# Decode gate in groups of 128 columns, sample tables issued earlier, and another rank order on VectorE, in a one-core hybrid decoder step

## The chip, the cores and the metric

One core of a Trainium2 chip runs the whole step. The metric is the device time of one launch in microseconds (us). The profile is one execution of the same program. Engines are named as the profile does: PE is TensorE, PEld its weight loads, DVE VectorE, ACT ScalarE, POOL GpSimd, SP SyncE; SPq and POOLq are the instruction queues of SyncE and GpSimd while they issue transfers. All matrices are float32.

## The reference, cut to what matters

One decoder layer is applied to a prompt of 512 tokens and to 8 decode samples of one token each. The tokens are normalised, projected by `w_in` (1024 x 3584, seven chunks of 512 columns: u, v and gate of branch A, q, k, v and gate of branch B), go through two branches, are gated, and are projected by `w_out` (1024 x 1024). The change touches branch B of the decode samples, a block-sparse attention over a paged cache of 4096 positions:

```python
k_full = cache_k[page_table[:, :own_first]].astype(f32).reshape(Bd, n_full, MOBA_BLOCK, H, D)
kmean = jnp.mean(k_full, axis=2)                      # 16 blocks of 256 positions per sample
gate = jnp.einsum('bhtd,bnhd->bhtn', qf, kmean)       # 8 heads x 16 blocks
_, sel = lax.top_k(gate, topk)                        # the 3 best blocks of each head
...
s = jnp.einsum('bhtd,bhtkd->bhtk', qf, kg.astype(f32)) * scale
scores.append(s - slopes * (tpos[None, None, :, None] - kpos).astype(f32))
p = jax.nn.softmax(jnp.concatenate(scores, axis=-1), axis=-1)
```

So for each sample all 16 key blocks (8.4 MB) are read to form the gate, while values are read only for the chosen blocks of each head.

## The kernel before, in words

**Order.** Every engine works through a list that `make_plan` writes before the kernel is built. It holds lanes per engine (for PE "gate score first turned attention side sample project", for DVE "first" and `DVE_LANES`, for SP "weights spread rows residual fetch gather", and a fictive lane Q for transfers), each step with an estimated duration and the steps it needs. The planner repeatedly takes the step that can start first; of several that can start now it takes the lane of the lowest rank number, which is its place in the string. The lists are fixed orders: an engine waits at a step that isn't ready, and everything behind it waits too. PE's quarter projections (`pj0`, `pj`, `op0`, `op`, 1.8 us each by the estimate) are what the small steps are fitted between. `PLAN_START` says from when each engine works by the plan.

**The decode samples.** For each sample b of 8: GpSimd issues 16 indirect loads of K blocks ("ld", L931), 512 KB each, into `K` with 18 slots, at most 5 ahead of what has landed. A load that reuses a slot waits until the selected keys of the earlier sample were multiplied (`s_ext`, `s_extp`). VectorE adds the two rows of each partition of a block ("ks", L744) into one of six slots of `ksum`. PE then sums over partitions by matmuls with the window `win`, which has a single column of ones ("gs", L1226): four key blocks are one group, each block has a column tile of 32 output rows, 512 moving columns, and group g adds into row g of each tile, so `GB` holds block 4g + j in row 32j + g. The first group of a sample waits for the product of the sample before (`s_gate`). VectorE's step "ga" (L1631 to L1659) multiplies `GB` by the q row of the sample that was broadcast to 128 partitions (`qb`), reduces over the 64 columns of each head (L1638), transposes (L1640), puts four pieces in one row per head (L1642, four copies), takes the top 8 and their indices and makes the selection in two forms. "ex" (L757, 16 of 24 products on VectorE, 8 on GpSimd) multiplies the selected keys by q; "pg" makes page numbers, on which value fetches wait (`s_sel`); "sr" (L1690) reduces the products to scores. The score lane is then a ping-pong of PE and VectorE: "bc" (bias), "mt" (maximum), "mb" (subtract, then exp on ScalarE), "pv0" and "pv1" (sum and values, L1251 and L1257). Value fetches (L728) are 48 transfers of 32 KB per sample, two thirds of them on SP.

**SyncE.** It loads the first weights, waits for x, loads weight chunk 1, the spatial weights and the small tables `gab`, `sgub`, `gain` (L789), then follows its list: rows out (L807 to L820), weight chunks (L825, chunk c when chunk c - 2 is used up), the q rows of all samples to memory (L833), and for each sample the broadcast of one q row to 128 partitions (`qb`, L841), for sample 0 after the stores of q have landed, otherwise after the selected keys of the sample before were multiplied. Behind the first of these `load_sample_tables` issues 20 small loads (L795 to L799) which the sample's branch A and the last steps need. `sumq` is slot 0 of `ksum`, `qs` holds the scaled q of the samples in four groups of 32 partitions.

**Prompt.** PE projects chunk after chunk (L1101), each of four token tiles as 8 matmuls of 128 x 512 per tile, the samples' columns of a chunk before the chunk's last tile ("spj", L1044: 8 x 4 matmuls of 128 columns in four column tiles), the prompt's own attention between them, and the output projection (L1210) at the end. A matmul of float32 has two records in the profile.

## Time and profile before

| | us |
|---|---|
| median of 3 runs | 418.33 |
| lowest and highest | 415.79, 429.66 |
| the profiled execution | 421.29 |
| span of its instructions | 419.5 |
| busy in it: PE, POOL, DVE, ACT | 390.1, 278.5, 263.2, 124.8 |
| mean granted clock of TensorE | 0.985 of full speed |

The span runs from the first to the last instruction; 1.8 us of the execution's own time lie around it. A busy matmul stream isn't necessarily at its peak, since ends of matmuls are modelled. "Idle before" is the time in which an engine had nothing running just before a group, with what ended most of it.

### The profile page before, as it was taken

Reading aid. Unit: us, or ns where it says so; the run is one execution under the profiler, and the core shown is the slowest. Engines: PE = TensorE matmul, PEld = TensorE weight load, DVE = VectorE, ACT = ScalarE, POOL = GpSimd, SP = SyncE. Lnnn points to the kernel's source line nnn. Section 1 sums busy time; section 2 is a strip of 40 time slices with the busy share of each in tenths; the row PEclk is TensorE's granted clock in tenths of the full one; section 3 lists DMA queues with packets and bytes.
Section 4 is the critical chain, followed back from the end, with each engine's and each line's share of the span. In section 5 each row is a group of like instructions: output and inputs, shape, how many; then the busy total and the mean of one; then the engine's idle time right before and its main releaser. Section 6 shows DMA issues by size and latency. Waiting matters only on the chain.

```text
span 419.5 us, 9227 instructions
## 1 busy us (share of the span) xinstructions
PE 390.1 (93%) x2790; PEld 183.9 (44%) x2790; DVE 263.2 (63%) x695; ACT 124.8 (30%) x279; POOL 278.5 (66%) x438
## 2 busy tenths in 40 slices
PE   7779996999999999999879999999898899989994
PEld 4534354334533454444534546345332454344451
DVE  1165495446944696459746996579656865694532
ACT  4211110000121436446634357546242012011020
POOL 6867764484668766757878777688768856675011
PEclk9999998999999999999989999999999899999998
DMA  8999389999599899977998199975999999925121
GB/s 274 368 395 375 123 268 381 336 287 284 198 352 361 189 354 345 333 185 270 292 316 241 34 367 344 308 155 155 337 367 328 318 380 397 198 63 108 67 99 53
DMA packets 78599, 111.22 MB, mean 265 GB/s; under 512 B 45744, under 2 KB 46896, under 8 KB 78552
## 3 DMA queue, kind: packets, MB, share of 16 engines
q0 software_dynamic: 22576, 71.45, 50.7%
q1 hardware_dynamic: 51992, 36.79, 31.3%
q10 hardware_dynamic: 3984, 2.41, 1.9%
q8 instruction: 22, 0.36, 0.4%
q14 instruction: 25, 0.20, 0.2%
HBM read 106.31 MB, written 4.29 MB: 264 GB/s over the span
## 4 chain that ended last, share of the span: by engine, by line
PE 18%; SPq 14%; DMA 7%; issue 7%; DVE 4%; POOL 3%; DVEq 1%; POOLq 0%; ACT 0%; ACTq 0%
PE PA L1210 14%; SPq L728 11%; DMA K<-in_cache_k,kidx 3%; DMA wbuf<-in_w_out 3%; DVE ksum L757 2%; DMA V<-in_cache_v 2%; POOL K L931 1%; SPq L724 1%; PE GB L1226 1%; PE SB L1044 1%; SPq L726 1%; PE SB L1196 1%; PE DC L1257 1%; POOL rstd L950 1%; POOL ksum L757 0%
## 5 line engine op out<-in xcount | busy, mean ns | idle before, releaser
L1101 PE MATMUL PA<-wbuf,hT 128*128 128x512 f32 x384 | 181.7, 611 | 1.2 <-DMA wbuf<-in_w_in 1.0
L931 POOL DMA_INDIRECT K<-in_cache_k,kidx x128 | 134.2, 1049 | 69.2 <-issue 36.4
L744 DVE TENSOR_TENSOR ksum<-K 128x512 f32<-128x512 f32 x128 | 86.2, 690 | 59.1 <-DMA K<-in_cache_k,kidx 52.6
L1101 PEld LDWEIGHTS PA<-wbuf,hT 128*128 128x128 f32 x384 | 69.2, 193 | 76.8 <-issue 74.2
L728 POOL DMA_DIRECT2D V<-in_cache_v x128 | 76.4, 599 | 16.8 <-issue 11.0
L1210 PE MATMUL PA<-wbuf,hT 128*128 128x512 f32 x128 | 59.2, 604 | 0.1
L757 DVE TENSOR_TENSOR ksum<-K,qb 128x128 f32<-128x128 f32 x128 | 41.1, 394 | 1.6 <-DVE selT L1658 1.3
L757 POOL TENSOR_TENSOR ksum<-K,qb 128x128 f32<-128x128 f32 x64 | 30.4, 507 | 12.2 <-DVE selT L1658 11.1
L1226 PE MATMUL GB<-ksum,win 128*32 128x512 f32 x256 | 34.1, 604 | 4.8 <-DVE ksum L744 4.8
L1210 PEld LDWEIGHTS PA<-wbuf,hT 128*128 128x128 f32 x128 | 22.9, 189 | 25.7 <-issue 25.2
L1101 PE MATMUL PA<-hT,wbuf 128*128 128x512 f32 x64 | 29.0, 599 | 0.0
L1690 DVE TENSOR_REDUCE sc<-ksum 128x48 f32<-128x3072 f32 x8 | 26.6, 3327 | 0.0
L1044 PE MATMUL SB<-wbuf,hTs 128*32 128x128 f32 x576 | 19.3, 289 | 6.3 <-DMA wbuf<-in_w_in 6.1
L1393 ACT ACTIVATE pr<-pr,smin 128x128 f32<-128x128 f32 (+3 forms) x32 | 17.7, 555 | 22.9 <-DVE smin L1580 22.8
L1359 ACT ACT_TABLE_LOAD x13 | 16.7, 1283 | 21.8 <-PE PA L1101 21.7
L947 POOL TENSOR_TENSOR rstd<-msum,nhalf 128x1 f32<-128x1 f32 x6 | 3.3, 550 | 27.6 <-DVE msum L1612 14.7
L1044 PEld LDWEIGHTS SB<-wbuf,hTs 128*32 128x32 f32 x576 | 16.4, 116 | 10.3 <-DMA wbuf<-in_w_in 5.0
L1402 ACT COPY pT<-SB 128x128 f32<-128x128 f32 (+3 forms) x32 | 12.6, 427 | 23.3 <-PE SB L1164 21.9
L1101 PEld LDWEIGHTS PA<-hT,wbuf 128*128 128x128 f32 x64 | 11.6, 190 | 13.7 <-issue 13.6
L1580 DVE CUSTOM_DVE_ANT_0 pr<-alibi,SB 128x128 f32<-128x128 f32 (+3 forms) x32 | 14.3, 484 | 4.4 <-PE SB L1155 4.3
L1257 PE MATMUL DC<-V,pex 128*32 128x64 f32 x768 | 13.9, 220 | 3.2 <-DMA V<-in_cache_v 3.2
L1305 ACT ACTIVATE junk<-PA 128x512 bf16<-128x512 f32 x8 | 4.8, 598 | 39.7 <-PE PA L1210 39.7
(226 smaller groups left out, 371.9 us busy)
## 6 DMA issues: line engine op xcount, KB each, us to landing
wbuf<-in_w_in SPq DMA_DIRECT2D x6, 2048.0 KB, 10.8
V<-in_cache_v SPq DMA_DIRECT2D x240, 32.0 KB
V<-in_cache_v POOLq DMA_DIRECT2D x128, 32.0 KB, 6.4
wbuf<-in_w_out SPq DMA_DIRECT2D x2, 2048.0 KB, 21.6
wbuf<-in_w_in SPq DMA_DIRECT2D x4, 512.0 KB, 10.3
K<-in_cache_k,kidx POOLq DMA_INDIRECT x128, 8.0
qb<-q_rows SPq DMA_DIRECT2D x8, 256.0 KB
v<-in_x_prompt ACTq DMA_DIRECT2D x2, 512.0 KB, 9.6
```

Of the source, the lines that this page charges most:

```text
L728: eng.dma_start(V[j * ROWS:(j + 1) * ROWS, x * TOP + k, :, :], v_pages[bass.ds(page, 1), :, :, HEAD[x] * HD:(HEAD[x] + 1) * HD] .rearrange ...
L744: eng.tensor_tensor(ksum[:, n % SUMS, :], K[:, at, 0, :], K[:, at, 1, :], ALU.add).then_inc(s_dsum, 1)
L757: last = eng.tensor_tensor(kq[:, x * TOP + k, :, :], K[:, bass.ds(n, 1), :, col:col + HD].rearrange("p a r d -> p (a r) d"), qb[:, col:col ...
L931: pool.indirect_dma_start(K[:, m % SLOTS, :, :].rearrange("p r w -> p (r w)"), None, k_rows, bass.IndirectOffsetOnAxis(ap=kidx[:, b, n:n + ...
L1044: last = pe.matmul(bank[32 * j:32 * j + 32, 0:P], src[:, kc, :], w[:, kc, j * P:(j + 1) * P], start=(kc == kcs[0]), stop=(kc == kcs[-1]), ...
L1101: last = pe.matmul(bank[:, :], lhs, rhs, start=(kc == 0), stop=(kc == KC - 1))
L1210: last = pe.matmul(bank[:, :], hT[:, kc, t * P:(t + 1) * P], wbuf[:, c % 2, kc, :], start=(kc == 0), stop=(kc == KC - 1))
L1226: last = pe.matmul(GB[32 * j:32 * j + 32, :], win[:, 31 - g:63 - g], ksum[:, (4 * g + j) % SUMS, :], start=(g == 0), stop=(g == G - 1), ti ...
L1257: last = pe.matmul(DC[32 * j:32 * j + 32, hh * HD:(hh + 1) * HD], pex[:, h, i, r:r + 1].broadcast_to([P, 32]), V[:, h * TOP + i, r, :], st ...
L1359: act.activation(dst, bank, fn, scale=sc_).then_inc(pa_free[n % 2], 1)
L1393: act.activation(pr[:, hh, 0:(i + 1) * P], pr[:, hh, 0:(i + 1) * P], ACT.Exp, bias=smin[:, hh:hh + 1], scale=-1.0, accum_out=ssum[:, 2 * p ...
L1690: dve.tensor_reduce(sc[:, :, :, :].rearrange("p h k r -> p (h k) r"), kq[:, :, :, :], AX.X, ALU.add).then_inc(s_scr, 1)
```

## The change

Three things are done. (1) The gate's sums are made in groups of 128 columns: for each key block four matmuls of 128 columns go to the four column tiles, so `GB` holds block n in row n of each tile, and tile j holds columns 128j to 128j + 127; the groups are 4, 4, 4, 2 and 2 blocks, and samples use the halves of `GB` in turn, so the wait is for the gate product of two samples back. The q row comes in the same form, by four loads to 32 partitions each (`qg`, in `qs`), ahead of `qb`; the gate waits for `qg`, the selected products wait for `qb`. The gate's product has 128 columns, the reduce is four instructions of 32 partitions, and the copies go. SyncE's q step waits for the gate product of the sample before, for sample 0 for the last reader of `qs`. (2) `load_sample_tables()` is called before SyncE's list. (3) In `DVE_LANES` "score" goes ahead of "gate sample". Four of the plan's numbers change with these.

```diff
+BATCHES = [(0, 4), (4, 8), (8, 12), (12, 14), (14, 16)]
...
+def batch_of(n):
+    return [lo <= n < hi for lo, hi in BATCHES].index(True)
...
-            add("SP", "spread", ("qb", 0), 4.0, ("SP", ("qst",)))
+            add("SP", "spread", ("qb", 0), 3.0, ("SP", ("qst",)))
...
             if n >= SUMS:
-                deps.append(("PE", ("gs", b, (n - SUMS) // 4)))
+                deps.append(("PE", ("gs", b, batch_of(n - SUMS))))
...
-        for g in range(G):
-            late = [("DVE", ("ks", b, n)) for n in range(4 * g, 4 * g + 4)]
-            add("PE", "gate", ("gs", b, g), 1.0, *late, *([("DVE", ("ga", b - 1))] if b else []))
+        for g, (lo, hi) in enumerate(BATCHES):
+            late = [("DVE", ("ks", b, n)) for n in range(lo, hi)]
+            add("PE", "gate", ("gs", b, g), 0.25 * (hi - lo), *late, *([("DVE", ("ga", b - 2))] if b >= 2 else []))
...
-        add("DVE", "gate", ("ga", b), 3.3, ("PE", ("gs", b, G - 1)), ("SP", ("qb", b)), *used)
+        add("DVE", "gate", ("ga", b), 2.8, ("PE", ("gs", b, len(BATCHES) - 1)), ("SP", ("qb", b)), *used)
...
-PLAN_START = {"PE": 4.5, "ACT": 3.5, "DVE": 1.0, "POOL": 8.4, "SP": 20.0, "Q": 12.0}
+PLAN_START = {"PE": 4.5, "ACT": 3.5, "DVE": 1.0, "POOL": 8.4, "SP": 28.0, "Q": 12.0}
...
-DVE_LANES = "attention groups norm out scale gate sample score tail"
+DVE_LANES = "attention groups norm out scale score gate sample tail"
...
-        sumq = ksum[:, 0, :]
+        sumq = ksum[:, 0, 0:P]
+        qg = qs[:, :]
...
             if n >= SUMS:
-                eng.wait_ge(s_gs, G * b + (n - SUMS) // 4 + 1)
+                eng.wait_ge(s_gs, len(BATCHES) * b + batch_of(n - SUMS) + 1)
...
         def multiply_selected(eng, b, which, name):
+            eng.wait_ge(s_qb, 16 * (b + 1))
...
+            load_sample_tables()
             for s in PLAN["SP"]:
...
+                    sp.wait_ge(*((s_gate, b) if b else (s_snr, 1)))
+                    for j in range(G):
+                        sp.dma_start(qg[32 * j:32 * j + 32, :],
+                                     q_rows[b:b + 1, j * P:(j + 1) * P].broadcast_to([32, P])).then_inc(s_qg, 16)
                     sp.dma_start(qb[:, :], q_rows[b:b + 1, :].broadcast_to([P, W])).then_inc(s_qb, 16)
-                    if b == 0:
-                        load_sample_tables()
...
-                    pe.wait_ge(s_dsum, NB * b + 4 * g + 4)
+                    lo, hi = BATCHES[g]
+                    pe.wait_ge(s_dsum, NB * b + hi)
...
-                    if g == 0 and b >= 1:
-                        pe.wait_ge(s_gate, b)
-                    for j in range(4):
-                        last = pe.matmul(GB[32 * j:32 * j + 32, :], win[:, 31 - g:63 - g],
-                                         ksum[:, (4 * g + j) % SUMS, :], start=(g == 0), stop=(g == G - 1),
-                                         tile_position=(0, 32 * j))
+                    if g == 0 and b >= 2:
+                        pe.wait_ge(s_gate, b - 1)
+                    for n in range(lo, hi):
+                        for j in range(G):
+                            last = pe.matmul(GB[32 * j:32 * j + 32, (b % 2) * P:(b % 2 + 1) * P], win[:, 31 - n:63 - n],
+                                             ksum[:, n % SUMS, j * P:(j + 1) * P], start=(n == 0), stop=(n == NB - 1),
+                                             tile_position=(0, 32 * j))
...
-                    dve.wait_ge(s_gs, G * (b + 1))
-                    dve.wait_ge(s_qb, 16 * (b + 1))
-                    dve.tensor_tensor(sumq, GB[:, :], qb[:, :], ALU.mult).then_inc(s_gate, 1)
+                    dve.wait_ge(s_gs, len(BATCHES) * (b + 1))
+                    dve.wait_ge(s_qg, 16 * G * (b + 1))
+                    dve.tensor_tensor(sumq, GB[:, (b % 2) * P:(b % 2 + 1) * P], qg, ALU.mult).then_inc(s_gate, 1)
...
-                    link(dve.tensor_reduce(g128[:, 0:H].rearrange("p (x j) -> p j x", x=2),
-                                           sumq.rearrange("p (j x d) -> p j x d", j=G, x=2), AX.X, ALU.add))
-                    link(dve.transpose(gT[:, :], g128[:, :]))
-                    for j in range(4):
-                        last = dve.tensor_copy(g16[:, :, j], gT[32 * j:32 * j + H, 0:G])
+                    for j in range(G):
+                        last = dve.tensor_reduce(g128[0:32, j:H:G], sumq[32 * j:32 * j + 32, :].rearrange("p (x d) -> p x d", x=2),
+                                                 AX.X, ALU.add)
                     link(last)
-                    gates = g16[:, :, :].rearrange("h g j -> h (g j)")
+                    link(dve.transpose(gT[0:32, :], g128[0:32, :]))
+                    gates = gT[0:H, 0:NB]
```

## Rows read from the trace of the kernel before

**Rows 1.** The page: busy time of the engines, and two lines of the 40 slices

```profile
PE 390.1 (93%) x2790; PEld 183.9 (44%) x2790; DVE 263.2 (63%) x695; ACT 124.8 (30%) x279; POOL 278.5 (66%) x438
...
PEclk9999998999999999999989999999999899999998
DMA  8999389999599899977998199975999999925121
```

**Rows 2.** Waits of PE: waited for, us in total, times, longest

```profile
PE SB L1044 <- DMA wbuf<-in_w_in: 6.1, 3, 3.5
PE GB L1226 <- DVE ksum L744: 4.8, 4, 1.7
PE DC L1257 <- DMA V<-in_cache_v: 3.2, 2, 2.5
```

**Rows 3.** Windows: PE, PEld, DVE, ACT, POOL busy (x), PEclk, DMA share, GB/s

```profile
60.00:70.00 10.00, 6.52 (x34) 2.97 (x36) 7.73 (x13) 0.00 (x0) 5.64 (x7) 0.94 1.03 383
70.00:80.00 10.00, 10.00 (x77) 5.21 (x70) 3.30 (x9) 0.61 (x2) 4.92 (x5) 0.89 1.07 350
```

**Rows 4.** Timeline of PE, first and last long wait, a projection, chain's end

```profile
69.08 3.43 PE L1044 MATMUL SB<-wbuf,hTs 128*32 128x128 f32 x64 [3.48 <-DMA wbuf<-in_w_in]
...
373.51 0.21 PE L1251 MATMUL DC<-psm,one 128*32 128x2 f32 x5 [2.04 <-issue]
...
405.80 1.95 PE L1044 MATMUL SB<-wbuf,hTs 128*32 128x128 f32 x64
...
413.57 0.60 ACT junk L1305
```

**Rows 5.** Timeline of SyncE's queue, 17 to 59 us

```profile
17.98 13.18 SPq L789 DMA_DIRECT2D sgub<-in_sgu_b  x1
31.20 3.84 SPq L789 DMA_DIRECT2D gain<-in_sgu_gain  x1
...
36.92 1.35 SPq L833 DMA_DIRECT2D q_rows<-qs  x4
46.13 0.34 SPq L841 DMA_DIRECT2D qb<-q_rows  x1
46.52 0.43 SPq L795 DMA_DIRECT2D gains<-in_sgu_gain  x1
...
56.46 0.67 SPq L799 DMA_DIRECT2D xs<-in_x_sample  x1
...
58.21 0.39 SPq L825 DMA_DIRECT2D wbuf<-in_w_in  x1
```

**Rows 6.** Gate of sample 0, key load after it, all gates, a 128-column group

```profile
49.49 0.69 DVE L1634 TENSOR_TENSOR ksum<-GB,qb 128x512 f32<-128x512 f32 x1 [3.24 <-PE GB L1226]
50.22 0.69 DVE L1638 TENSOR_REDUCE g<-ksum 128x8 f32<-128x512 f32 x1
...
51.18 0.89 DVE L1642 COPY g<-gT 8x4 f32<-8x4 f32 x4
52.11 0.17 DVE L1645 MAX8 top<-g 8x8 f32<-8x16 f32 x1
...
59.74 0.98 POOL L931 DMA_INDIRECT K<-in_cache_k,kidx  x1 [1.87 <-DVE ksum L757]
...
L1634 DVE TENSOR_TENSOR ksum<-GB,qb x8: 691/692/692, 49.5 to 365.2; 128x512 f32<-128x512 f32 x8
...
L1527 DVE SCALAR_TENSOR_TENSOR vn<-vn,rstd,gain 128x128 f32<-128x128 f32 x16 | 4.5, 347 | 1.6 <-POOL rstd L950 1.5
```

**Rows 7.** The gate's matmuls: busy, mean ns; weight loads: min/median/max ns

```profile
L1226 PE MATMUL GB<-ksum,win 128*32 128x512 f32 x256 | 34.1, 604 | 4.8 <-DVE ksum L744 4.8
...
L1226 PEld LDWEIGHTS GB<-ksum,win x256: 105/108/110, 28.1 to 364.1; 128*32 128x32 f32 x128
```

**Rows 8.** Timeline of SyncE's queue, 307 to 325 us

```profile
307.45 17.02 SPq L728 DMA_DIRECT2D V<-in_cache_v  x12
324.56 0.54 SPq L825 DMA_DIRECT2D wbuf<-in_w_out  x1
```

More of the change, by code:

```diff
@@ L506, in hymba_kernel @@
         iota16 = sb("iota16", [H, NB])
-        g16 = sb("g16", [H, G, 4])
         top8 = sb("top8", [H, 8])
@@ L602, in hymba_kernel @@
         s_qb = sem("q_row_spread")
+        s_qg = sem("q_row_spread_by_groups")
         s_yas = sem("yas_ready")
```

## The prediction, made before the changed kernel was run

> **What bounds the kernel now.** I read first the page's busy shares and slices [rows 1]. TensorE is busy for 390.1 of 419.5 us. No other engine is above 66%, but the DMA engines show 9 in most slices up to slice 35, with troughs of 1 and 2 between: two resources are nearly full, and the transfers have gaps. Then I read who kept TensorE waiting [rows 2]. The largest entries are weight chunks (6.1 in three waits, the longest 3.5), the decode sums (4.8) and decode values (3.2); two single waits of 2 us follow. In order of time the waits after 30 us are 3.48, 0.57, 1.10, 2.12, 0.30, 0.73, 1.71, 0.85, 2.50, 0.19 and 2.04: eleven, 15.6 us; the first and the last stand in [rows 4]. Third, the windows of 10 us with a granted clock below 1 [rows 3]: 0.94 and 0.89 from 60 to 80 us; the same pattern is at 210 (0.83) and at 320 and 330 (0.91, 0.92). The first two lose (0.06 + 0.11) x 10 = 1.7 us, 210 to 220 loses 0.17 x 10 and 320 to 340 the same: three falls, 5.1 us, each right after a TensorE wait (the page's clock slices show them in slices 7, 21 and 32). So what a change can give is 15.6 + 5.1 = 20.7 us if TensorE's work stays as it is; the head (7.7 us of waits) and the tail (413.6 to 419.5) are out of its reach. A faster decode chain gives nothing by itself: in the last stage the last sample's last projection is at 405.80 and a finished prompt projection still follows until 413.57 [rows 4].
>
> **The largest wait.** At 65.6 TensorE finishes what it has and sits until 69.08 for weight chunk 2; it then runs 64 records of the sample's projection in 3.43 us where the same group takes 1.95 at full clock [rows 4], so for part of them the lower of the two levels (1.2 and 2.4 GHz) was granted. Why was the chunk late? SyncE's own queue tells [rows 5]: a 13.18 us stall issuing sgub, a 3.84 us gain, the q rows out at 36.92 to 38.27, their landing awaited until 46.13, qb out, then the samples' tables from 46.52 to 57.13, two row stores, and only at 58.21 the load of chunk 2, 10.9 us ahead of its landing. The projection of chunk 0 that frees its buffer had ended at 55.16.
>
> **Part 1: tables ahead of the plan.** Twenty DMAs (46.52 to 57.13, 10.6 us) move to right behind gain, which ends at 35.04. They then end at 45.7, if they stall no more than now. The chunk 2 load can go out as its buffer comes free, at 55.2 in place of 58.21. Its transfer ran beside the key loads that restart at 59.74 [rows 6]; issued 3 us earlier, and with the keys restarting later (below), it lands at 66 at the latest and, alone, by about 61. The 3.48 us go, and the clock fall behind them (1.7): -5.2, bounds that and 0, if the chunk lands as late as now. Behind the projection stands the first sample's maximum, whose input was done at 66.6, so at most 1 us can take the wait's place. The price is on the q path: the four q stores, behind the tables, go out at 45.7 to 47.1, or 1.8 later if the k rows (1.38) and a row tile (0.37) keep their place ahead. Landing took 7.8 us behind gain's data and the keys; now the keys of sample 0 have landed, so I take 2.5 (bounds 1 and 7.8). Then four qg loads: 4 x 0.43 = 1.7 to issue, and a landing of at most 3.4 (qb went out at 46.13 and was used at 49.49). The first gate starts at 53.5 to 55 where it started at 49.49 [rows 5, 6]: 4 to 5 us late. The gate is shorter (part 2), so the keys of sample 1 restart 3 to 4 us late. TensorE has prompt projections to do and doesn't notice; the transfers have only exchanged their order, chunk 2 ahead of the keys. Net on the path: 0, bounds -2 and +4.
>
> **Part 2: gate by 128-column groups.** On TensorE a sample now has 16 matmuls of 512 columns (32 records) in 4 groups, afterwards 64 of 128 columns (128 records) in 5 groups. Nothing in the kernel is that gate, but the sample's projection has its exact form: 128x32 weights, 128 moving columns, four column tiles in turn. 64 records take 1.95 us [rows 4], the present group of 8 records 1.07 (34.1 / 32) [rows 7], 1.00 of it before the next work starts. So 128 records are 2 x 1.9 = 3.8 us, plus 0.06 for each group's start, against 4 x 1.0: +0.1 us per sample, +0.9 in all. Bounds: -1 and the loads fully exposed (last rival). The last group holds two key blocks, 0.54 us for 1.0.
> On VectorE the gate's chain from 49.49 to the maximum at 52.11 is 2.62 us: product 0.69, reduce 0.69, transpose 0.21, four copies 0.89, and links [rows 6]. Afterwards: a product of 128 columns 0.30; four reduces of 32 partitions, each 0.29 alone, and overlapped as other 128-column instructions are (16 of 347 ns in 4.5 us, 0.28 each, so 0.07 overlap), 0.95 to 1.1; transpose 0.21; no copies; with links 1.6. That is -1.0 per sample (bounds -1.3 and -0.4). With the shorter last group, the turn from the last key to the next key load is 1.5 us shorter, seven times: the last gate, at 365.2 after seven periods of 45.1 [rows 6], comes up to 10 us earlier, less the 4 of part 1.
> What that is worth on TensorE: the three waits for decode sums after 30 us (1.10, 1.71, 0.85 = 3.7) shrink, but the order of TensorE's work is planned again with the new costs and 8 more entries, so I take half, -1.8 (bounds -3.7 and +2), and half of one more clock fall, -0.9.
> On SyncE each sample has four more issues, 4 x 0.43 = 1.7 us, right behind the product of the selected keys and ahead of its value fetches. SyncE issued twelve value fetches without a break from 307.45 to 324.47, and the w_out load behind them at 324.56 [rows 8]. The 64 KB more per sample are under 1% of its traffic (8.4 MB of keys). I put +1.0 on TensorE's waits for values, bounds 0 and three stages at loaded rates (third rival). The new waits (the bank's half free two samples back, the gate's product before the q load, qb before the selected products) are met long before, except at sample 0, counted above.
>
> **Part 3: VectorE's ranks.** Score steps (0.15 to 0.27 us each, eight or so per sample) go ahead of key sums of 0.69. They cost nothing new; a key sum is late by under 0.8 us, and only one of the last two of a sample passes that on. It can shorten the 2.12 and the 2.04 us waits; they sit in a planned order, so I take 0, bounds -4 and +1.
>
> **Sum.** -5.2 + 0.9 - 1.8 - 0.9 + 1.0 = -6.0 us. The profiled execution took 421.3 (span 419.5 and 1.8 around it), which would become 415.3. The median of the runs is 418.3, 3 less, with 415.8 the fastest; the same 6.0 from the median gives 412.3, with a range of its own of 408 to 417.
>
> **Rivals.** *The waits move* (0.26). The order is planned anew by estimates that miss by some us; a new wait of 2 to 3 us with a clock fall of 1.7 can stand where the old one stood. For: eleven waits in 390 us without one cause. Against: the 3.48 had a plain cause that goes. -5.2 + 4.2: 417.3.
> *Most mid-run waits go* (0.19). Earlier keys, shorter gates and quicker softmax steps let all but 4 us of waits and one fall go: 15.6 - 4 + 3.4 = 15, less 0.9 and 1: -13, 405.3. For: all transfers but the first chunks are issued behind the decode chain. Against: the values' waits (5.3) hang on SyncE, which gets more to do.
> *SyncE becomes the bound from sample 5 on* (0.06), the case that ends slower. Under load an issue took 17.02 / 12 = 1.42 us [rows 8], so four more cost 5.7 per sample, and TensorE waits for values and w_out directly there. Three samples: +17, less the 6 gained: +11, 429. It decides once SyncE has no idle time ahead of a sample's fetches; against it, these are 12 of 240 fetches, and the new loads go out before a sample's fetches, not among them.
> *The added weight loads are exposed* (0.04). A load takes 108 ns [rows 7]; if one in four were not hidden, 768 more x 27 ns = 20.7 us, less 6: 433. Against: 64 such loads with their matmuls took 1.95 us [rows 4], 30 ns a pair, which is the streaming alone. The Trainium skill, "TensorE: Matmul & The Clock Gate", section "The mechanism" of its part on packing, says that weight loads overlap with running matmuls only when the row group differs, and here all four column tiles have the same rows. By that rule the loads would show; the trace does not agree, so the case has little chance.
>
> **How the numbers follow.** Likeliest 0.45 at 412.3, then 0.26, 0.19, 0.06, 0.04. The range of 8 in 10 reaches from 404 (inside the second rival) to 420 (above the first). Faster by over 2%, which is below 410.0: the second rival, 0.19, and a quarter of the likeliest, 0.11. Slower by over 2%, above 426.7: 0.10, the last two. 2% is about what a measurement of this kernel tells from no change. Same: 0.60.
>
> **What would show it.** Right: no TensorE wait at chunk 2's sample projection and no clock fall near 70 us; SyncE's tables ending at 46 and the chunk 2 load at 55; the first gate at 53 to 55; gate from product to maximum in 1.6 us; 1,024 records at the gate's matmul line in 30 to 34 us of busy time; the last gate near 358 to 362; TensorE busy still about 390. Wrong: a new wait of over 2 us in TensorE's list, tables that stall SyncE as sgub did (then q is 10 us late), or value waits above 6 us.

## The result and the profile after

The changed kernel takes 434.09 us (median of 4 runs, 429.64 to 437.93) beside 419.98 for the kernel before on the same chip: 1.030 of its time, 95% interval 1.017 to 1.044. It is slower, by an interval that begins a little below 2%; 412.3 was forecast, and the range ended at 420. Ratios, here and below, compare the runs in the faster of the two states that executions of this program show, medians and ranges are of all runs, and the two profiled executions of this section were both slow ones. The profiled execution took 437.93 us with a span of 435.6 (before 421.29 and 419.5).

The page of the changed kernel, busy times and two slice lines, for [rows 1]:

```profile
PE 395.6 (91%) x3558; PEld 205.1 (47%) x3558; DVE 257.2 (59%) x687; ACT 121.0 (28%) x276; POOL 278.1 (64%) x438
...
PEclk9999997999999989999999999999998979999998
DMA  8999397999799899997997599929999999825121
```

VectorE has 6 us less to do and TensorE 5.5 more; nothing of the 16 us is work of another engine. The waits of TensorE, for [rows 2], and the windows with a low clock, for [rows 3] (columns as there):

```profile
PE GB L1239 <- DVE ksum L751: 8.0, 7, 2.2
PE DC L1246 <- DVE spread L1685: 6.4, 1, 6.4
PE SB L1055 <- DMA wbuf<-in_w_out: 5.8, 1, 5.8
PE SB L1055 <- DMA wbuf<-in_w_in: 2.5, 2, 1.5
PE DC L1270 <- DMA V<-in_cache_v: 2.5, 1, 2.5
```

```profile
60.00:70.00 10.00, 3.59 (x8) 1.74 (x8) 8.96 (x30) 0.00 (x0) 5.70 (x10) 0.74 0.71 248
70.00:80.00 10.00, 9.89 (x112) 5.24 (x111) 7.42 (x16) 0.61 (x2) 5.85 (x6) 0.92 1.01 324
330.00:340.00 10.00, 7.54 (x61) 3.55 (x60) 9.85 (x25) 1.51 (x4) 7.25 (x14) 0.83 1.05 276
340.00:350.00 10.00, 4.92 (x67) 2.25 (x65) 3.97 (x10) 0.21 (x1) 5.84 (x7) 0.90 1.06 357
350.00:360.00 10.00, 9.30 (x90) 6.16 (x91) 3.58 (x10) 3.09 (x6) 4.13 (x6) 0.76 1.05 352
```

A window not shown, 160 to 170, has 0.83. The 3.5 us wait for weight chunk 2 is gone as forecast, and the window in which it stood is worse: TensorE is busy for 3.59 of 10 us. Two waits of 6.4 and 5.8 us are new, and those for the decode sums have grown from 4.8 to 8.0. Summed in order of time, TensorE's waits after 30 us are 26.4 us where they were 15.6. The granted clock stood at the lower level for 20.5 us ahead of 410 us (10.2 before), but part of that lies in the waits themselves: TensorE was busy at that level for 13.9 us (9.9 before), worked out from the starts and ends in the trace, which loses 7.0 us in place of 5.0. The gate's matmuls are 2.2 us more (below). 10.8 + 2.0 + 2.2 = 15.0, against 16.1 of span.

TensorE at the two new waits, and at the projection where [rows 4] has the old one:

```profile
68.12 0.59 PE L1246 MATMUL DC<-spread,one 8*128 8x24 f32 x2 [6.41 <-DVE spread L1685]
...
74.08 1.95 PE L1055 MATMUL SB<-wbuf,hTs 128*32 128x128 f32 x64
...
350.70 1.93 PE L1055 MATMUL SB<-wbuf,hTs 128*32 128x128 f32 x32 [5.78 <-DMA wbuf<-in_w_out]
```

SyncE's queue, for [rows 5] and [rows 8]:

```profile
17.62 14.06 SPq L797 DMA_DIRECT2D sgub<-in_sgu_b  x1
31.72 4.65 SPq L797 DMA_DIRECT2D gain<-in_sgu_gain  x1
...
47.56 0.68 SPq L807 DMA_DIRECT2D xs<-in_x_sample  x1
48.29 1.47 SPq L820 DMA_DIRECT2D out<-ks  x4
49.80 1.31 SPq L842 DMA_DIRECT2D q_rows<-qs  x4
52.05 1.70 SPq L852 DMA_DIRECT2D qs<-q_rows  x4
53.79 0.43 SPq L854 DMA_DIRECT2D qb<-q_rows  x1
...
55.79 0.92 SPq L834 DMA_DIRECT2D wbuf<-in_w_in  x1
```

```profile
321.66 2.21 SPq L871 DMA_DIRECT2D qT<-in_x_prompt  x2
...
325.89 2.76 SPq L735 DMA_DIRECT2D V<-in_cache_v  x4
328.75 0.53 SPq L834 DMA_DIRECT2D wbuf<-in_w_out  x1
```

The tables end at 48.24 instead of 45.7: `gain` before them was out 1.3 us later than in the kernel before, and one table took 1.64 us to issue. The landing of the q stores took 1 us instead of 2.5, so the q row loads go out at 52.05. Chunk 2 goes out at 55.79, 0.6 late. At the other end w_out goes out at 328.75 (before 324.56), and it took 21.9 us to land, where it took about 12 (TensorE's first use of it in the kernel before is at 336.3).

The first gate, the key load behind it, and the gate's groups of instructions, for [rows 6] and [rows 7]:

```profile
58.18 0.29 DVE L1647 TENSOR_TENSOR ksum<-GB,qs 128x128 f32<-128x128 f32 x1 [11.15 <-DMA qs<-q_rows]
58.50 1.15 DVE L1652 TENSOR_REDUCE g<-ksum 32x2 f32<-32x128 f32 x4
59.92 0.17 DVE L1657 MAX8 top<-gT 8x8 f32<-8x16 f32 x1
...
67.54 0.98 POOL L942 DMA_INDIRECT K<-in_cache_k,kidx  x1 [1.87 <-DVE ksum L765]
```

```profile
L1647 DVE TENSOR_TENSOR ksum<-GB,qs x8: 281/290/292, 58.2 to 381.7; 128x128 f32<-128x128 f32 x8
...
L1239 PE MATMUL GB<-ksum,win 128*32 128x128 f32 x1024 | 36.3, 276 | 8.0 <-DVE ksum L751 8.0
```

The gate's own costs are nearly right: 1.74 us from product to maximum (1.6 forecast), 36.3 us for the 1,024 records (30 to 34 forecast). But the first gate is at 58.18, not at 53.5 to 55, and the last at 381.7, not at 358 to 362.

### The profile page after: what moved, and what is told of

Same layout as the page of the kernel before. It is cut to its first block and busy times, and to the rows that moved or that the text cites. A ratio compares the mean times of both kernels' runs of the same rounds, so it can differ in the third digit from the quotient of the medians.

```text
span 435.6 us, 10793 instructions
## 1 busy us (share of the span) xinstructions
PE 395.6 (91%) x3558; PEld 205.1 (47%) x3558; DVE 257.2 (59%) x687; ACT 121.0 (28%) x276; POOL 278.1 (64%) x438
## 5 line engine op out<-in xcount | busy, mean ns | idle before, releaser
L942 POOL DMA_INDIRECT K<-in_cache_k,kidx x128 | 132.8, 1037 | 79.8 <-issue 42.2
L1239 PE MATMUL GB<-ksum,win 128*32 128x128 f32 x1024 | 36.3, 276 | 8.0 <-DVE ksum L751 8.0
L765 POOL TENSOR_TENSOR ksum<-K,qb 128x128 f32<-128x128 f32 x64 | 32.4, 537 | 16.2 <-issue 9.0
L1239 PEld LDWEIGHTS GB<-ksum,win 128*32 128x32 f32 x1024 | 25.5, 109 | 35.2 <-DVE ksum L751 23.8
L765 DVE TENSOR_TENSOR ksum<-K,qb 128x128 f32<-128x128 f32 x128 | 38.4, 371 | 2.6 <-DVE selT L1670 1.9
L1112 PE MATMUL PA<-hT,wbuf 128*128 128x512 f32 x64 | 30.8, 627 | 0.0
L1112 PEld LDWEIGHTS PA<-hT,wbuf 128*128 128x128 f32 x64 | 12.1, 200 | 13.2 <-issue 13.1
L1415 ACT COPY pT<-SB 128x128 f32<-128x128 f32 (+3 forms) x32 | 12.3, 426 | 17.4 <-PE SB L1175 17.1
## 6 DMA issues: line engine op xcount, KB each, us to landing
wbuf<-in_w_out SPq DMA_DIRECT2D x2, 2048.0 KB, 21.9
```

What stands on the lines that cost most here:

```text
L765: last = eng.tensor_tensor(kq[:, x * TOP + k, :, :], K[:, bass.ds(n, 1), :, col:col + HD].rearrange("p a r d -> p (a r) d"), qb[:, col:col ...
L942: pool.indirect_dma_start(K[:, m % SLOTS, :, :].rearrange("p r w -> p (r w)"), None, k_rows, bass.IndirectOffsetOnAxis(ap=kidx[:, b, n:n + ...
L1112: last = pe.matmul(bank[:, :], lhs, rhs, start=(kc == 0), stop=(kc == KC - 1))
L1239: last = pe.matmul(GB[32 * j:32 * j + 32, (b % 2) * P:(b % 2 + 1) * P], win[:, 31 - n:63 - n], ksum[:, n % SUMS, j * P:(j + 1) * P], start ...
```

## The experiments

Two things were to be told apart at first: what each part does alone, and whether the single waits of the trace are the cause. Each expectation stands in the words in which it was written ahead of its run; its letters (A, B, O, M and so on) are theories that it defines. Ratios are to the kernel before on the same chip, with 95% intervals.

### Each part alone

Part 1 alone (tables first):

```diff
+            load_sample_tables()
             for s in PLAN["SP"]:
...
-                    if b == 0:
-                        load_sample_tables()
```

> The kernel before with part 1 alone (tables ahead of SyncE's list, the plan's SyncE start at 28, q step costed 3.0). Theory A (the slow-down is part 1: q reaches the gate 8.7 us late, 58.2 instead of 49.5, TensorE's first bias step sits in wait, and the whole key stream stays late): +8 to +14 us over before, first gate at 57 to 59, keys of sample 1 restart at 66 to 68. Theory B (the 128-column gate costs it, through four more q loads per sample and more records): within 3 us of before. Theory C (any new plan moves the time by some per cent): between -5 and +10, without the pattern of A.

Measured: 1.002 (0.998 to 1.006), which is theory B.

```profile
53.92 0.69 DVE L1633 TENSOR_TENSOR ksum<-GB,qb 128x512 f32<-128x512 f32 x1 [7.38 <-DMA qb<-q_rows]
```

```profile
64.56 0.37 PE L1232 MATMUL DC<-spread,one 8*128 8x24 f32 x2 [1.44 <-DVE spread L1672]
...
70.97 0.27 PE L1237 MATMUL DC<-ident,mx 128*8 128x128 f32 x1 [2.24 <-DVE mx L1703]
```

The first lines are VectorE's first gate and TensorE's timeline of this kernel. With `qb` alone in the old form the gate is at 53.92, inside the forecast. Chunk 2 no longer waits, and 1.44 + 2.24 us of waits for the first sample's scores have taken its place. The step of the prediction that allowed them "at most 1 us" was wrong already here: part 1 is worth nothing.

Part 2 alone (the gate and q loads as in the diff, tables and ranks as before):

```diff
+                    for j in range(G):
+                        sp.dma_start(qg[32 * j:32 * j + 32, :],
...
+                    for n in range(lo, hi):
+                        for j in range(G):
+                            last = pe.matmul(GB[32 * j:32 * j + 32, (b % 2) * P:(b % 2 + 1) * P], win[:, 31 - n:63 - n],
```

> The kernel before with part 2 alone (gate by 128-column groups, its q loads and waits; tables where they were, VectorE's ranks as before). A: first gate at 50 to 53, -4 to +2 us against before. B: +6 to +14. C: anything from -6 to +8.

Measured: 440.07 us median (432.5 to 442.78), beside 423.02 for the kernel before (418.12 to 427.64). No ratio with an interval is on record; it is at the far side of B.

```profile
79.90 3.64 PE L1056 MATMUL SB<-wbuf,hTs 128*32 128x128 f32 x64 [12.12 <-DMA wbuf<-in_w_in]
```

This is TensorE at chunk 2, whose load goes out at 61.69, behind the keys' restart at 60.26, and lands 18.2 us later; before it took 10.9.

Part 3 alone:

```diff
-DVE_LANES = "attention groups norm out scale gate sample score tail"
+DVE_LANES = "attention groups norm out scale score gate sample tail"
```

> The kernel before with part 3 alone (score ahead of gate and sample in VectorE's lanes). A and B: within 3 us of before. C: up to 6 us either way, with waits of TensorE at other places than before's.

Measured: 1.002 (0.997 to 1.007). The ranks cost nothing, as forecast.

The changed kernel with part 1 undone:

```diff
-            load_sample_tables()
             for s in PLAN["SP"]:
...
+                    if b == 0:
+                        load_sample_tables()
```

> The changed kernel without part 1 (tables behind the first q broadcast again, SyncE start 20). A: 8 to 14 us less than the changed kernel's 434, so 418 to 424, first gate at 50 to 53 and no wait of over 2 us at the first bias step. B: still 428 to 434. C: between, with a large wait elsewhere.

Measured: 1.029 (1.020 to 1.038), with a wait of 9.68 us for chunk 2 at 77.51 and no late q. The first theory (part 1, which makes q late, is the cause) fell: with it and without it the kernel is equally slow. What is common to both is the new gate with the order made for it.

### Repairs of the waits that the trace shows

The tables go behind the load of chunk 3, so that they are ahead of neither q nor chunk 2; in the kernel before and in the changed kernel:

```diff
                     sp.dma_start(wbuf[:, c % 2, :, :], w_src(c)).then_inc(s_w[c % 2], 16)
+                    if c == 3:
+                        load_sample_tables()
```

> The kernel before with the sample tables issued behind the load of weight chunk 3 (SyncE idle there from 96 to 105), q step costed 3.0. Theory B1 (the start is decided by when chunk 2's load goes out relative to the restart of the key loads: packets of both share the transfer engines in turn, so 3 us later out means 7 or more later landed): chunk 2 out by 56, landed before 66, no wait and no fall of the clock there, 3 to 6 us faster than before. Theory B2 (the start doesn't matter, the loss is spread over all samples by the gate's form): within 2 us of before.

> The changed kernel with the tables behind the load of weight chunk 3 and SyncE's plan start at 20 as before the change. B1: first gate at 50 to 52, no wait of over 2 us before 100 us, 8 to 12 us less than the changed kernel, so a ratio to before of 0.995 to 1.01. B2: the ratio stays at 1.025 to 1.035.

Measured: before with late tables 1.0015 (0.997 to 1.007), with 0.93 us of the chunk 2 wait left, so B1's 3 to 6 us didn't come; the changed kernel 1.011 (1.000 to 1.023), between B1 and B2. Its profiled execution, the slowest of its four (439.12; the others took 423.24 to 429.52), has a wait of 5.84 us for chunk 4 at 159.52 with the clock at the lower level for 10.2 us, and one of 7.46 us for w_out.

w_out ahead of the residual's loads in SyncE's list:

```diff
+    PLAN["SP"].remove(("res",))
+    PLAN["SP"].insert(PLAN["SP"].index(("wl", 7)) + 1, ("res",))
```

> The changed kernel with one step of SyncE's list moved: the residual's 2.5 MB go out behind the first w_out chunk, not ahead of it. Theory R (the 5.8 us wait for w_out at 350 is the 2.5 MB ahead of it in the same queue): w_out lands by 342, that wait goes, 4 to 8 us less than the changed kernel (ratio to before 1.015 to 1.02), unless the residual becomes the late one. Rival (the decode chain sets the end, the last gate at 381 and 54 us behind it): no change, ratio 1.03.

Measured: 1.0115 (1.006 to 1.017), better than expected; by the medians of all runs it is 1.020. The wait for w_out is gone, and 3.31 us for decode sums stand 7 us later:

```profile
339.61 1.08 PE L1057 MATMUL SB<-wbuf,hTs 128*32 128x128 f32 x32
...
346.89 1.94 PE L1241 MATMUL GB<-ksum,win 128*32 128x128 f32 x32 [3.31 <-DVE ksum L753]
```

The first bias step of TensorE moved back in its list, to two places ahead of the sample's maximum:

```diff
+    PLAN["PE"].remove(("bc", 0))
+    PLAN["PE"].insert(PLAN["PE"].index(("mt", 0)) - 1, ("bc", 0))
```

> The changed kernel with one step of TensorE's list moved: the first bias step (bc 0) behind two more quarter projections. Theory S (the 6.4 us wait at 61.7 is TensorE standing at a step whose input is late while projections are ready behind it): the wait shrinks to 2 to 3 us, 3 to 6 us less than the changed kernel (ratio to before 1.015 to 1.02). Rival (the late key stream sets the time, and TensorE's stand there is free): ratio 1.03.

Measured: 1.019 (1.005 to 1.034), with waits of 3.77 and 1.46 us in place of 6.41. The intervals of this run and of late tables in the changed kernel overlap with the changed kernel's own, 1.017 to 1.044, so neither gain is shown. Late tables and w_out first together:

> The changed kernel with both moves: tables behind the load of weight chunk 3, and the first w_out chunk ahead of the residual. If the two losses found so far (start, and w_out behind 2.5 MB) are the whole, the ratio to before is 0.99 to 1.00; each alone gave 1.011. If they share one cause (TensorE late by the plan's new order), 1.005 to 1.012.

Measured: 1.026 (1.017 to 1.036), worse than both bounds of the expectation. The two repairs, 1.011 each, aren't additive; a wait of 7.26 us for chunk 4 stands in this trace too.

### Order against mechanism

The new gate with the whole order and the four groups of before, once with the tables where they were and once with late tables; and the old gate (512 columns) with the changed kernel's order, five groups and early tables (the first cut is against the changed kernel, the second against the kernel before):

```diff
-BATCHES = [(0, 4), (4, 8), (8, 12), (12, 14), (14, 16)]
+BATCHES = [(0, 4), (4, 8), (8, 12), (12, 16)]
...
```

```diff
+                    for n in range(lo, hi):
+                        j, r = n % 4, n // 4
+                        last = pe.matmul(GB[32 * j:32 * j + 32, :], win[:, 31 - r:63 - r],
+                                         ksum[:, n % SUMS, :], start=(r == 0), stop=(r == G - 1),
```

> The new gate mechanism (128-column matmuls, the q row in four loads, halves of the bank, short VectorE steps) in exactly the order that the kernel before has on every engine: four groups of four blocks, its plan, its ranks, its place of the tables. Theory O (the loss is the new order): ratio 0.99 to 1.00. Theory M (the mechanism itself: four more loads per sample ahead of the value fetches, and late chunk 2): ratio 1.015 to 1.03, with chunk 2's load out at 60 or later and a wait of over 6 us for it.

> The one before with the tables behind the load of weight chunk 3, so that chunk 2's load isn't held. O: 0.985 to 1.00, the same as with the tables in place. M with the start as the whole loss: 0.985 to 1.00, but at least 0.015 below the run with the tables in place. M with a loss in every sample: 1.01 or more.

> The mirror: the gate as before (512-column matmuls, one q broadcast, four copies) in the order of the changed kernel: its plan with five groups per sample, its ranks, its tables ahead of the list. O: ratio 1.02 to 1.04, with w_out behind the residual and a wait of 4 to 8 us for it. M: 0.995 to 1.01.

Measured: 1.028 (1.018 to 1.038), 1.037 (1.027 to 1.047) and 1.024 (1.015 to 1.034). Each costs by itself. The new gate is slow in an order that was made for the old one, and the new order is slow with the old gate; the expectations had set these two against each other, and both came. With late tables chunk 2 isn't waited for, and the time isn't less. The wait for w_out that was to mark the new order is not in the trace of the third; its largest are 4.07 us at the first bias step and 3.58 us for values.

Then the waits for chunk 4 and chunk 2 were put beside two starts: that of the chunk's load and that of the keys' restart.

| kernel | chunk | load out | keys restart | wait of TensorE |
|---|---|---|---|---|
| before | 4 | 145.22 | 150.05 | 0.57 |
| changed | 4 | 150.29 | 153.78 | 0.98 |
| new gate, old order | 4 | 151.41 | 154.20 | 2.47 |
| changed, tables late | 4 | 147.73 | 147.79 | 5.84 |
| the same, w_out first | 4 | 148.17 | 147.92 | 7.26 |
| new gate, old order, tables late | 4 | 145.39 | 145.54 | 6.94 |
| before | 2 | 58.21 | 59.74 | 3.48 |
| new gate, old order | 2 | 60.39 | 60.50 | 5.45 |
| part 1 undone | 2 | 60.25 | 59.26 | 9.68 |
| part 2 alone | 2 | 61.69 | 60.26 | 12.12 |

With a head start of about 3 us or more the wait is at most 2.5 us, without one it is 5 to 12 us. In the transfer records of the new gate in the old order with late tables, a chunk that is alone gets about 400 packets of 2,048 bytes in 2 us; beside keys it gets about 141, and the keys 127 packets of 4,096 bytes. The numbers of packets are nearly equal, so that the keys take nearly two thirds of the bytes.

The slower landing isn't the whole wait. At chunk 2 it is most of it: 12.3, 17.3 and 18.2 us from load to landing in the last three rows, 10.9 in the kernel before. At chunk 4 the three long waits have landings of 11.8 to 13.1 us beside 9.2 to 10.6 in the three rows above them, 1 to 4 us more, and in the same three TensorE came to the chunk 5.0 to 6.0 us after its load went out, where it came 7.2 to 9.6 us after it in the others. There a load that is late for TensorE counts as much as the collision.

So the keys were held until the chunk has landed, in three kernels (the cut is of the first two, for chunk 4; the third, the kernel before with late tables, has `(1, 2)` and `16 * 1`, for chunk 2):

```diff
+                    if (b, n) == (3, 2):
+                        pool.wait_ge(s_w[0], 16 * 2)
                     load_k(NB * b + n)
```

> The new gate in the old order with the tables late, and one wait more: GpSimd's first key load after the restart for sample 3 waits until weight chunk 4 has landed. Theory N (the restarted keys take two thirds of the engines from the chunk: 4096-byte packets against 2048-byte ones, in turn): the chunk lands by 152, TensorE's wait of 6.9 us and the clock's fall at 152 go, 6 to 11 us less than the same kernel without the hold (1.037), so a ratio of 1.010 to 1.022. Rival (the transfers' total bounds this stretch and holding the keys only moves the lack to them): 1.03 to 1.04, with later decode sums waited for instead.

> The changed kernel with its tables late, its first w_out chunk ahead of the residual, and keys of sample 3 held for chunk 4. N: 6 to 11 us less than without the hold (1.026), a ratio of 1.00 to 1.012. Rival: 1.02 to 1.03.

> The kernel before with the tables late, and the keys of sample 1 held until chunk 2 has landed. There the chunk is out 5 us ahead of the restart, so the hold is short: N: within 0.5 per cent of before. Rival (any hold of the keys is paid in full, 1 us of hold is 1 us of time): 1.005 to 1.01.

Measured: 1.030 (1.019 to 1.041) for the new gate in the old order, where 1.037 was without; 1.026 (1.016 to 1.036) for the changed kernel with all three repairs; 1.008 (1.002 to 1.014) for the kernel before with late tables (1.0015 without the hold). All three are where the rival had them.

```profile
153.14 2.91 PE L1058 MATMUL SB<-wbuf,hTs 128*32 128x128 f32 x64 [3.21 <-DMA wbuf<-in_w_in]
```

```profile
74.20 1.91 PE L1228 MATMUL GB<-ksum,win 128*32 128x512 f32 x8 [4.63 <-DVE ksum L744]
```

The first line is of the first of the three kernels, where 6.94 has become 3.21 and the waits for sums went from 10.0 to 11.6 us; the second of the third, where the hold costs a wait of 4.63 us for sums. In both, what was held was waited for. Taking the collision away by holding the keys brings back nothing that the intervals show, so it isn't the root by itself.

### The four loads on SyncE

What makes chunks late for their head start is SyncE's list. The last three kernels take the new gate's costs apart. The first is the new gate in the old order with late tables, with ScalarE issuing the four q row loads of samples 1 to 7:

```diff
-                    sp.wait_ge(*((s_gate, b) if b else (s_snr, 1)))
-                    for j in range(G):
...
                     act.activation(pex[:, :, :, :], sc[:, :, :, :], ACT.Exp).then_inc(s_pex, 1)
+                    if s[1] < B - 1:
...
+                        for j in range(G):
+                            act.dma_start(qg[32 * j:32 * j + 32, :],
+                                          q_rows[s[1] + 1:s[1] + 2, j * P:(j + 1) * P].broadcast_to([32, P])).then_inc(s_qg, 16)
```

> The kernel of the run with the new gate, before's order and late tables (1.037 of before's time), with one thing moved: the four 128-column loads of the q row of samples 1 to 7 are issued by ScalarE, behind its step that serves the score's exponentials of the sample before, instead of by SyncE ahead of the row broadcast. Theory that SyncE's time for these issues (5.7 us per sample under load) makes its later fetches late: ratio falls by 0.01 or more, to 1.015 to 1.027, and the w_out load goes out 3 to 6 us earlier. Rival, that the cost is the shorter gate's keys that now run beside weight chunk 4 and before the last samples' values: 1.03 to 1.04 as before, the wait of 6.9 us at the sample's projection of chunk 4 stays at 5 to 8 us, with its clock fall.

Measured: 1.002 (0.995 to 1.010), where the kernel with them on SyncE had 1.037. (All ten runs, 419.95 to 432.96, have a median 0.9% above that of the thirteen of before.) The wait for chunk 4 fell from 6.94 (first line, loads on SyncE) to 2.29 (second, on ScalarE):

```profile
157.35 3.64 PE L1056 MATMUL SB<-wbuf,hTs 128*32 128x128 f32 x64 [6.94 <-DMA wbuf<-in_w_in]
...
151.94 2.72 PE L1057 MATMUL SB<-wbuf,hTs 128*32 128x128 f32 x64 [2.29 <-DMA wbuf<-in_w_in]
```

The two queues of SyncE, first with the loads on it, then without:

```profile
145.39 0.46 SPq L833 DMA_DIRECT2D wbuf<-in_w_in  x1
145.96 1.90 SPq L853 DMA_DIRECT2D qs<-q_rows  x4
147.90 0.44 SPq L855 DMA_DIRECT2D qb<-q_rows  x1
...
149.13 0.65 SPq L735 DMA_DIRECT2D V<-in_cache_v  x1
```

```profile
141.73 0.47 SPq L833 DMA_DIRECT2D wbuf<-in_w_in  x1
145.10 0.33 SPq L856 DMA_DIRECT2D qb<-q_rows  x1
...
147.07 0.64 SPq L735 DMA_DIRECT2D V<-in_cache_v  x1
```

The keys restart at the same time in both (145.54 and 145.35). The chunk goes out 3.7 us earlier without the loads, since SyncE ends the fetches and stores of the sample before earlier: first value fetches of samples 0 and 1 at 60.67 and 105.55, with the loads at 62.81 and 110.28. The profiled executions (spans 430.8 and 422.1) differ by less than the ratios do: TensorE's waits after 30 us are 23.5 and 16.7, and 4.7 of these 6.8 us are the wait for chunk 4. No wait for values over 0.6 us stands in the trace with the loads, so a late value fetch is not what TensorE waited for there; the late chunk is. My expectation had the sign of this theory, but put it at 1.015 to 1.027, and w_out went out 6.6 us earlier, not 3 to 6. It also set the collision at chunk 4 against the theory as its rival, where it is one chain: SyncE late, chunk late, collision.

The second is the kernel before with the four loads added and read by nothing:

```diff
+                    for j in range(G):
+                        if b:
+                            sp.wait_ge(s_qg, 16 * G * b)
+                        sp.dma_start(qs[32 * j:32 * j + 32, :],
+                                     q_rows[b:b + 1, j * P:(j + 1) * P].broadcast_to([32, P])).then_inc(s_qg, 16)
                     sp.dma_start(qb[:, :], q_rows[b:b + 1, :].broadcast_to([P, W])).then_inc(s_qb, 16)
```

> The kernel before, with nothing but four more loads of 128 columns of the q row per sample on SyncE ahead of the row broadcast (into qs, which nothing reads any more; the gate is before's). It doubles the suspected cost alone. Theory that these 28 later loads and the 4 first ones are a good part of what the new gate costs without its benefit: chunk 2 goes out at 60 us or later instead of 58.2, and the ratio is 1.01 to 1.02. Rival, that the loads hide in SyncE's idle time and the transfers: ratio 0.997 to 1.004, chunk 4 out within 1 us of 145.2.

Measured: 1.018 (1.000 to 1.035), as the theory had it, with an interval whose lower end just reaches 1. Neither mark was met: chunk 2 went out at 58.57 (not at 60 or later) and chunk 4 at 143.94: not the chunks but the sums now wait.

```profile
PE GB L1235 <- DVE ksum L745: 11.9, 8, 3.5
```

The third is the kernel before with two of four groups of each gate in pieces of 128 columns:

```diff
+                    for c, w in ((0, W),) if g in (0, G - 1) else tuple((c * P, P) for c in range(4)):
...
+                            last = pe.matmul(GB[32 * j:32 * j + 32, c:c + w], win[:, 31 - g:63 - g],
+                                             ksum[:, (4 * g + j) % SUMS, c:c + w], start=(g == 0), stop=(g == G - 1),
```

> The kernel before, with the second and third of the four groups of each sample's gate cut in pieces of 128 columns (64 of the 128 matmuls become 256, 640 records in all instead of 256); the sums, the banks and all waits are the same. Theory that the added records and weight loads cost only what the changed kernel's own line says (36.3 us for 1,024 records against 34.1 for 256, so 1.1 us for half): the line's busy time is 34.5 to 36 us and the ratio 0.997 to 1.005. Rival, that weight loads are exposed in every such group (my last rival of the prediction, half of its 20.7 us): line at 42 us or more, ratio 1.01 to 1.025.

Measured: 1.011 (0.997 to 1.025), which tells neither; the line of the page does:

```profile
L1227 PE MATMUL GB<-ksum,win 128*32 128x128 f32 (+1 forms) x640 | 34.3, 341 | 5.9 <-DVE ksum L744 5.9
```

34.3 us of busy time for 640 records, where 256 took 34.1 [rows 7]: the added weight loads aren't exposed (the rival wanted 42), and its profiled span is 419.9.

### What the loads do in a sample

The time from the selection (VectorE's last instruction for it, the cast of the page words) to SyncE's first value fetch, by sample, worked out from the starts in each trace:

| kernel | from sample 0 to 6, us |
|---|---|
| before | 1.1, 0.9, 1.1, 1.1, 1.1, 1.1, 1.5 |
| part 1 alone | 1.1, 0.9, 1.1, 1.1, 1.1, 1.1, 1.9 |
| old gate, changed order | 1.6, 0.9, 1.1, 1.1, 1.1, 1.1, 1.5 |
| half the gate in pieces | 1.1, 0.9, 1.1, 1.1, 1.1, 1.1, 1.1 |
| new gate, loads on ScalarE | 1.1, 1.4, 1.1, 1.1, 2.0, 1.1, 1.1 |
| before with four more loads | 2.1, 2.9, 3.1, 2.7, 2.1, 3.0, 2.1 |
| new gate, old order, tables late | 2.1, 6.5, 2.9, 2.1, 3.5, 3.0, 2.9 |
| changed | 2.6, 1.9, 2.1, 3.0, 4.3, 2.4, 3.2 |

The three kernels of this table with the loads on SyncE are later by 1 us or more at nearly every sample (0.6 the least; 5.6 once, where the late tables stand ahead of the loads); of the 28 times of the other changed ones one is over 0.6 late. In four kernels that aren't in the table, part 1 undone and the three with w_out first, the time of sample 6 is 1.1, not late, so the lag isn't the same in every order. The rows for sample 2, of before and of the changed kernel:

```profile
150.69 0.14 DVE L1676 CAST selw<-vals 8x6 int32<-8x6 f32 x1
151.77 0.64 SPq L728 DMA_DIRECT2D V<-in_cache_v  x1
```

```profile
153.53 1.73 SPq L852 DMA_DIRECT2D qs<-q_rows  x4
154.42 0.14 DVE L1688 CAST selw<-vals 8x6 int32<-8x6 f32 x1
155.30 0.42 SPq L854 DMA_DIRECT2D qb<-q_rows  x1
156.50 0.64 SPq L735 DMA_DIRECT2D V<-in_cache_v  x1
```

The step waits until the selected keys were multiplied, and the selection is cast 0.9 us after that (q row out at 149.80 in the kernel before, loads from 153.53 in the changed one). The single `qb` of before is out in 0.33 us and in time; five issues in its place, 2.2 us, are not.

## Why the prediction was wrong, point by point

**SyncE's four loads: +1.0 (the step that failed).** The price of the issues was right (1.7 forecast; 1.70 to 1.91 measured, once 2.65). What failed is that only TensorE's waits for values were charged with them, and the reason given against the rival, that "the new loads go out before a sample's fetches, not among them". The loads are let go when the selected keys are multiplied, and the fetches behind them by the selection, which is ready 0.9 us later; the loads take longer than that, so the first fetch of nearly every sample goes out late. The delay passes to the stores, the weight chunks and the next row, and at chunk 2 or 4 it makes the chunk late for TensorE and decides who goes first on the transfers. In the new gate in the old order with late tables it costs 3.5% (about 14 us) by the run with the loads on ScalarE against the one with them on SyncE (0.022 to 0.047 by the two intervals; 0.024 by the medians of all runs; 8.7 us by the two profiled executions), and 1.8% (7.5 us, interval 0 to 3.5%) by the run that adds them to before. The rival "SyncE becomes the bound", 429 us with a chance of 0.06, came nearest (1.026 of before by its own working, 1.030 measured). Its place was wrong: not from sample 5 on but from the first one, and 1.7 to 2.7 us per sample rather than 5.7.

**Part 1: -5.2, with "net 0" for the late q.** The wait for chunk 2 went as forecast. The tables ended 2.5 us later than allowed (48.24 for 45.7), and the four loads took 4.4 us to land after the last was out, so the first gate was 8.7 us late in place of 4 to 5. "TensorE has prompt projections to do and doesn't notice" was the error: its list has the first sample's bias step at a place that it reached at 61.7, and it sat there 6.41 us, while no other step may pass. In the run with part 1 alone, where the gate was 4.4 us late, the waits were 1.44 + 2.24. The old gate with the changed order had a 4.07 us wait at that step and costs 2.4%, though its fetches aren't late. There the selection of sample 0 is 8 us late (68.2 for 60.1), and the last samples' are still 6 to 9 late (335.1 for 329.5, 380.3 for 371.3). That the late start is the cause of the whole 2.4% is what I think, not shown: with part 1 alone 4 us of lateness had vanished by the second sample (109.3 for 109.1).

**The shorter gate: -1.0 per sample, then -1.8 and -0.9 on TensorE.** VectorE's part came as worked out. The rest didn't come: the waits for sums rose from 4.8 to 8.0 with more time at the lower clock, and the last gate was 16.5 us later, not up to 10 earlier less 4. The step "the turn ... is 1.5 us shorter, seven times" treated the decode samples as bound by the gate. The DMA share is 1.01 to 1.07 in all but one of the windows shown here and in [rows 3]; that earlier keys go onto transfers that are full is how I read this, not shown by a run of its own. Even with the loads off SyncE (1.002) the shorter gate brought nothing that can be measured.

**"The transfers have only exchanged their order."** That was right for chunk 2 in the changed kernel, and it is at work in the waits of 5 to 12 us in six of the kernels, as most of them at chunk 2 and in part at chunk 4. An order isn't free when 0.2 us decides: the keys restart on VectorE's and GpSimd's word, the chunk on SyncE's. My sum had no term for this, nor for a chunk that goes out late for TensorE.

**w_out.** That wait was in no forecast. The residual's loads (3.5 us of issues) and four value fetches stood ahead of it in the new order, and its landing took 21.9 us among the value fetches, obs stores and keys. Putting it first moved the wait to the sums.

**TensorE's records: +0.9 for 2.2 measured,** with the loads hidden. The changed kernel's weight loads have 25.5 us of busy time within 36.3, and the run with half the gate in pieces adds 0.2 us. The rival of exposed loads is out.

**Part 3: 0.** Right.

**Clock.** Each of the two new waits has a stretch at the lower level, which begins while TensorE stands: at 64.7 in the wait from 61.7 to 68.1, and at 348.0 in the one from 344.9 to 350.7. The forecast counted all time at the lower level as lost; by the part in which TensorE was busy it is 7.0 us in place of 5.0. So the clock adds about a fifth to the 10.8 us of added waits, and the sum had it only as a gain.

**What stays open.** The changed kernel with its q loads on ScalarE wasn't run. By the runs above the loads are what the new gate costs in the old order, and the changed order has a cost of its own without them, so which of the two makes the changed kernel slow isn't shown; they don't add up (1.028 and 1.024 apart, 1.030 together). Why the changed kernel with all three repairs stays at 1.026, with a profiled span of only 424.1, isn't settled: its four runs go from 426.55 to 433.36, and their median is 1.017 of that of the thirteen runs of before, where the changed kernel's is 1.034, so the repairs may be worth more than 1.026 says. The best kernel with the new gate is level with before; none beat it.

## What to carry to other kernels

When a change adds issues to a queue, find the event that releases them and ask what else in that queue is released by it or just behind it: if these are the bulk fetches, they go out late at each round, however low the engine's load looks, and whatever stands behind them in the list does too. Then move the small loads to an engine that is free at that moment, before any reordering. In a kernel with transfers near saturation, a faster step that starts transfers earlier may be worth nothing by itself, as here (1.002), and it may put them beside a load that TensorE waits for; look at each weight chunk at when it goes out, when TensorE needs it, and who starts first.

## What the runs showed of the hardware that I had not expected

Which engine issues a small load can matter more than what it moves. The Trainium skill, "DMA: Bandwidth & Descriptors", section "Issuing engines are not separate DMA queues", says that starting transfers on several engines saves only the sequencer's time, "which is usually small relative to the DMA itself". The runs fit the first half: the loads move the same 64 KB per sample either way, and only who issues them differs. The second doesn't hold here: the issues of the first sample's four loads take 1.70 us, and they land 4.4 us after the last is out; with those of samples 1 to 7 on ScalarE instead of SyncE, 1.037 became 1.002.

A 2 MB weight chunk took 10.9 us to land in the kernel before and 18.2 when the keys had started 1.4 us ahead of it; from 68 to 70 us there it got 145 packets of 2,048 bytes and the keys 130 of 4,096.

One small table, `sgub`, held SyncE's queue for 14.06 us (13.18 before, [rows 5]) and `gain` for 4.65, while the 20 tables behind them took 0.4 to 0.9 us each, but for one of 1.64.
